# Turning two tiles of a last norm in front of the last matmul unit, and sharing its scaling between two engines

## The diff under test

The weighted copies go into the buffers act (even tiles) and rs (odd tiles), which are free by then, and no longer into full, which the squares use. Copies 0 and 1 are made right after the square of tile 6, and TensorE turns them in front of unit 7, the last one; copies 2 and 3 are made after the square of tile 7 and turned in front of the token sums. Scaling is shared: VectorE does the even tiles, ScalarE the odd ones, in five pieces of 128 columns. The eight units of the last third are written out rather than looped.

```diff
@@ -504,6 +504,7 @@
         pt_ready, pv_ready, o_ready, pz_ready = sem("pt_ready"), sem("pv_ready"), sem("o_ready"), sem("pz_ready")
         o_T, oT_ready, oT_out = sem("o_T"), sem("oT_ready"), sem("oT_out")
         stage_in = [sem("stage_in0"), sem("stage_in1")]
+        finb_ready = sem("finb_ready")
         fin_T, fin_ready, y_out = sem("fin_T"), sem("fin_ready"), sem("y_out")
 
 
@@ -708,7 +709,8 @@
 
             for f in range(2, KT + 1, 2):
                 c = slice((f - 2) * P, f * P)
-                sp.wait_ge(fin_ready, f)
+                sp.wait_ge(fin_ready, f // 2)
+                sp.wait_ge(finb_ready, f // 2)
                 sp.dma_start(y_prompt[0, 64:448, c].rearrange("(t p) c -> p t c", p=P), ytok[:, 1:4, c]).then_inc(y_out, 16)
                 sp.dma_start(y_sample[0, :, c], ytok[0:64, 0, c]).then_inc(y_out, 16)
                 sp.dma_start(y_prompt[0, 0:64, c], ytok[64:128, 0, c]).then_inc(y_out, 16)
@@ -933,6 +935,22 @@
                 act.activation(dst[:, m, 0:2 * half], src, ACT.Copy, scale=par[:, PC_NORM + KT * which + m:PC_NORM + KT * which + m + 1])\
                     .then_inc(xhi_ready, 1)
 
+            def gain(f):
+
+                if f >= 2:
+                    act.wait_ge(fin_T, PRIMED + f - 1)
+                act.activation(G["rs" if f % 2 else "act"][:, :], G["h"][:, f, :], ACT.Copy,
+                               scale=par[:, PC_NORM + KT * NORM_FINAL + f:PC_NORM + KT * NORM_FINAL + f + 1]).then_inc(sc_ready, 1)
+
+            def scale_back(f):
+
+                act.wait_ge(fin_T, PRIMED + f + 1)
+                for t in range(TILES):
+                    m = DENSE_ROWS[t]
+                    ins = act.activation(ytok[0:m, t, f * P:(f + 1) * P], bank(2 * (f % 4), P, m, at=t * P), ACT.Copy,
+                                         scale=rcol[0:m, t:t + 1])
+                ins.then_inc(finb_ready, 1)
+
             def ffn(slots, hh, b, last=False):
 
                 def gate_duo(i, n):
@@ -986,6 +1004,9 @@
                                 if not last:
                                     upper_g(xuh, m, NORM_MIX, G["h"][:, m, :])
                                 square(m)
+                                if last and m == 6:
+                                    gain(0)
+                                    gain(1)
                         st.dve.up(3 * KT)
 
             G = F1
@@ -1247,18 +1268,19 @@
                     upper_g(G["xbh"], m, NORM_FFN2, G["h"][:, m, :])
                     square(m)
             ffn((1, 0), xah, 4, last=True)
-            for f in range(KT):
-                if f == 2:
-                    act.wait_ge(ss_summed, roots.up())
-                    act.activation(rcol[:, 0:4], bank(7, 4, at=504), ACT.Sqrt, scale=1.0 / D, bias=epsb[:, 0:1])
-                    act.activation(rcol[0:64, 4:5], bank(7, 1, 64, at=508), ACT.Sqrt, scale=1.0 / D, bias=epsb[0:64, 0:1]).then_inc(root_ready, 1)
-                act.wait_ge(dve_free, PRIMED + 7 * KT + 2 * KT + f + 1)
-                if f < 2:
-                    act.wait_ge(sq_used, roots.n * (KT - 1) + KT - 2 + f)
-                else:
-                    act.wait_ge(fin_T, PRIMED + f - 1)
-                act.activation(G["full"][:, f % 2, :], G["h"][:, f, :], ACT.Copy,
-                               scale=par[:, PC_NORM + KT * NORM_FINAL + f:PC_NORM + KT * NORM_FINAL + f + 1]).then_inc(sc_ready, 1)
+            gain(2)
+            gain(3)
+            act.wait_ge(ss_summed, roots.up())
+            act.activation(rcol[:, 0:4], bank(7, 4, at=504), ACT.Sqrt, scale=1.0 / D, bias=epsb[:, 0:1])
+            act.activation(rcol[0:64, 4:5], bank(7, 1, 64, at=508), ACT.Sqrt, scale=1.0 / D, bias=epsb[0:64, 0:1]).then_inc(root_ready, 1)
+            gain(4)
+            gain(5)
+            act.wait_ge(rs_ready, roots())
+            for f in range(1, KT, 2):
+                scale_back(f)
+                if f + 5 < KT:
+                    gain(f + 5)
+                    gain(f + 6)
 
 
         @block.vector
@@ -1655,7 +1677,7 @@
             dve.reciprocal(rcol[:, 0:4], rcol[:, 0:4])
             dve.reciprocal(rcol[0:64, 4:5], rcol[0:64, 4:5]).then_inc(rs_ready, 1)
             dve.wait_ge(rs_ready, roots())
-            for f in range(KT):
+            for f in range(0, KT, 2):
                 dve.wait_ge(fin_T, PRIMED + f + 1)
                 pv = bank(2 * (f % 4), TILES * P).rearrange("p (t c) -> p t c", t=TILES)
                 dve.tensor_tensor(ytok[:, 0:4, f * P:(f + 1) * P], pv[:, 0:4, :],
@@ -1712,7 +1734,7 @@
                                     start=True, stop=True)
                 ins.then_inc(ss_summed, 1)
 
-            def ffn(slots, xh, xl, hh, hl, sums, opening=lambda at: None):
+            def ffn(slots, xh, xl, hh, hl, sums, opening=lambda at: None, closing=None):
 
                 def gate_duo(s, n, tiles_after=None, a_between=lambda at: None, b_between=lambda at: None):
                     duo_split()
@@ -1740,6 +1762,17 @@
                         for n, s in enumerate(slots):
                             gate_duo(s, n)
                     xr.up(nt)
+                    if closing is not None and t0 + nt == FF // P:
+                        for m in range(KT):
+                            if m % 2 == 0:
+                                duo_split()
+                            if m == KT - 1:
+                                closing()
+                            pe.wait_ge(x_ready, xr() - 1)
+                            pe.wait_ge(dve_free, st.dve(PRIMED - 1))
+                            unit(slots[m // 2 % 2], m % 2, hh, hl, nt, 2 * (m % 4), before_last=lambda: pe.wait_ge(x_ready, xr()))
+                            st.dve.up()
+                        continue
                     with looped(pe, 2, st.all(), [2, 0, 0, 4, 0, 4]) as i:
                         for n, s in enumerate(slots):
                             duo_split()
@@ -2025,24 +2058,34 @@
                         st.dve.up()
 
             xr.up(KT)
-            ffn((1, 0), G["xbh"], G["xbl"], xah, xal, (0, 1, 2, 4))
-            pe.wait_ge(dve_free, PRIMED + 9 * KT + 6)
-            for f in range(KT):
-                if f == 2:
-                    pe.wait_ge(ss_ready, roots.up())
-                    for t in range(TILES):
-                        m = DENSE_ROWS[t]
-                        ins = pe.matmul(bank(7, 1, m, at=504 + t), G["ss"][:, t * P:t * P + m], ones[:, 0:1], start=True, stop=True)
-                    ins.then_inc(ss_summed, 1)
+            def last_turn(f):
+
                 pe.wait_ge(sc_ready, KT + f + 1)
-                if f == 3:
-                    pe.wait_ge(root_ready, roots())
-                if f >= 4:
-                    pe.wait_ge(fin_ready, f - 3)
+                if f < 4:
+                    pe.wait_ge(dve_free, PRIMED + 9 * KT + 4 + f + 1)
+                elif f % 2:
+                    pe.wait_ge(finb_ready, (f - 5) // 2 + 1)
+                else:
+                    pe.wait_ge(fin_ready, (f - 4) // 2 + 1)
                 for t in range(TILES):
                     m = DENSE_ROWS[t]
-                    ins = turn(bank(2 * (f % 4), P, m, at=t * P), G["full"][:, f % 2, t * P:t * P + m])
+                    ins = turn(bank(2 * (f % 4), P, m, at=t * P), G["rs" if f % 2 else "act"][:, t * P:t * P + m])
                 ins.then_inc(fin_T, 1)
+
+            def first_turns():
+                last_turn(0)
+                last_turn(1)
+
+            ffn((1, 0), G["xbh"], G["xbl"], xah, xal, (0, 1, 2, 4), closing=first_turns)
+            last_turn(2)
+            last_turn(3)
+            pe.wait_ge(ss_ready, roots.up())
+            for t in range(TILES):
+                m = DENSE_ROWS[t]
+                ins = pe.matmul(bank(7, 1, m, at=504 + t), G["ss"][:, t * P:t * P + m], ones[:, 0:1], start=True, stop=True)
+            ins.then_inc(ss_summed, 1)
+            for f in range(4, KT):
+                last_turn(f)
 
 
 # ---- launch: one core; inputs and outputs as the reference has them ----
```

## What the kernel has to compute

```python
h = h + merged @ lw['w_out']
h = h + 0.5 * swiglu(rmsnorm(h, lw['norm_ffn2']), lw['ffn2_w_in'], lw['ffn2_w_out'])
...
def rmsnorm(x, g):
    xf = x.astype(jnp.float32)
    y = xf * lax.rsqrt(jnp.mean(xf * xf, axis=-1, keepdims=True) + EPS)
    return (y * g.astype(jnp.float32)).astype(x.dtype)
...
y_prompt = rmsnorm(hp[:, N_META:], norm_final)
y_sample = rmsnorm(hs, norm_final)
```

## Where the time went without the edit

| | |
|---|---|
| median of 3 runs | 2037.9 us (2036.96 to 2038.72) |
| profiled execution | 2038.52 us, span in the trace 2036.9 us |
| PE busy | 1981.3 us (97%) |
| DVE busy | 987.1 us (48%) |
| ACT busy | 754.2 us (37%) |
| POOL busy | 424.0 us (21%) |
| mean granted TensorE clock | 0.993 |

### One profiled run, no edit

How to read it: one execution, slowest core, us unless ns; L and a number is a source line. 1 busy time by engine, 2 the same in 40 slices (tenths; PEclk the granted TensorE clock), 3 DMA queues, 4 the chain that set the end, 5 groups by cost and what they waited for, 6 DMA issues and landing times. The chain is left out here.

```text
span 2036.9 us, 36874 instructions
## 1 busy us (share of the span) xinstructions
PE 1981.3 (97%) x14807; PEld 1930.6 (95%) x14807; DVE 987.1 (48%) x1713; ACT 754.2 (37%) x1362; POOL 424.0 (21%) x516
## 2 busy tenths in 40 slices
PE   6999999998999999999999999999999999999997
PEld 6999999997899989998999899999999999999997
DVE  4433342357873477347735772213454543343344
ACT  5221221245455545554555554433223322222123
POOL 1000000005644264415432643223110000000000
PEclk9999999999999999999999999999999999999998
DMA  5222223213325222522161215315433222222222
GB/s 155 67 87 74 82 83 83 72 57 110 94 86 174 66 67 74 176 64 81 60 196 44 81 60 168 100 58 154 130 111 107 84 83 85 81 82 86 80 67 62
DMA packets 226658, 190.04 MB, mean 93 GB/s; under 512 B 10881, under 2 KB 214977, under 8 KB 225377
## 3 DMA queue, kind: packets, MB, share of 16 engines
q1 hardware_dynamic: 221568, 173.76, 28.4%
q0 software_dynamic: 4416, 14.32, 2.3%
q10 hardware_dynamic: 544, 0.17, 0.0%
HBM read 168.89 MB, written 19.33 MB: 92 GB/s over the span
## 5 line engine op out<-in xcount | busy, mean ns | idle before, releaser
L1688 PE MATMUL ps<-xah,wh 128*128 128x296 f32 (+1 forms) x2336 | 516.9, 303 | 7.3 <-DVE xal L1293 4.3
L1688 PE MATMUL ps<-xah,wl 128*128 128x296 f32 (+1 forms) x2336 | 515.2, 302 | 0.0
L1688 PE MATMUL ps<-xal,wh 128*128 128x296 f32 (+1 forms) x2336 | 510.0, 300 | 0.0
L1688 PEld LDWEIGHTS ps<-xah,wh 128*128 128x128 f32 x2336 | 378.4, 190 | 8.7 <-DVE xal L1293 3.4
L1688 PEld LDWEIGHTS ps<-xal,wh 128*128 128x128 f32 x2336 | 379.8, 189 | 0.0
L1688 PEld LDWEIGHTS ps<-xah,wl 128*128 128x128 f32 x2336 | 377.4, 189 | 0.1
L797 POOL TENSOR_TENSOR wl<-raw,wh 128x512 fp32r<-128x512 f32 (+1 forms) x184 | 231.9, 1268 | 412.1 <-ACT wh L912 412.1
L1688 PE MATMUL ps<-xbl,wh 128*128 128x288 f32 (+1 forms) x1312 | 282.6, 297 | 0.0
L1688 PE MATMUL ps<-xbh,wh 128*128 128x288 f32 (+1 forms) x1312 | 281.1, 295 | 1.2 <-DVE xbl L1287 1.2
L1688 PE MATMUL ps<-xbh,wl 128*128 128x288 f32 (+1 forms) x1312 | 280.7, 295 | 0.0
L904 ACT ACTIVATE wh<-raw 128x2048 fp32r<-128x2048 f32 x84 | 160.1, 1906 | 243.8 <-PE ps L1688 243.8
(11 more groups left out here) (273 smaller groups left out, 2435.6 us busy)
## 6 DMA issues: line engine op xcount, KB each, us to landing
raw<-in_ffn_w_in_dram SPq DMA_DIRECT2D x88, 512.0 KB, 5.0
raw<-in_w_in_dram SPq DMA_DIRECT2D x80, 512.0 KB, 4.6
raw<-in_ffn_w_out_dram SPq DMA_DIRECT2D x32, 512.0 KB, 4.0
brow<-acs_rows SPq DMA_DIRECT2D x8, 1184.0 KB, 6.4
raw<-in_w_br_ssm_dram SPq DMA_DIRECT2D x16, 512.0 KB, 4.0
raw<-in_ffn_w_out_dram SPq DMA_DIRECT2D x16, 384.0 KB, 3.5
bias<-bias_rows SPq DMA_DIRECT2D x32, 160.0 KB, 5.0
os_spill<-yT SPq DMA_DIRECT2D x8, 592.0 KB, 3.0
```

The source lines that it names most:

```text
L1688: ins = pe.matmul(bank(b + a, half), w[:, slot, k, j * P:(j + 1) * P], x[:, k, a * half:(a + 1) * half], start=(k == 0 and w is wh and x i ...
```

## On the chip

New time over old: 1.0031, so close to no change.

| | before | changed |
|---|---|---|
| median | 2037.67 us (8 runs, 2035.73 to 2039.41) | 2044.7 us (8 runs, 2043.7 to 2046.17) |
| ratio to before | | 1.0031, 95% interval 1.0022 to 1.0039 |
| profiled execution, its span | 2038.52 us, 2036.9 us | 2043.7 us, 2042.0 us |
| mean granted clock of the profiled execution | 0.993 | 0.992 |

The medians lie 7.0 us apart; by the ratio the changed kernel is slower by 6.3 us, with an interval of 4.5 to 7.9 us (the ratio's, times 2037.67). The two profiled executions lie 5.1 us apart in their spans; the one of the changed kernel was the shortest of its eight runs.

What follows compares the result with a forecast made beforehand. TensorE was taken to set the pace until its last unit, then a serial tail of about 19 us ending in SyncE's stores. Added costs of 4.0 + 0.6 + 0.3 us, plus 1.2 for the clock, gave 2044.0 us, between 2041.8 and 2047.0.

Steps and rivals of the forecast that it cites:

- The main cause: In front of unit 7: TensorE waits for add, square and first copy, then does two turns; 4.0 us more.
- The second term: Before the first store: ScalarE makes copies 4 and 5 before scaling tile 1, so the first pair finishes 0.6 us later.
- The clock: In unit 7: a gap in front of it can make part of it run at half clock; 1.2 us.
- the step that the reciprocals come equally late after the last unit: Behind unit 7: copies, turns, sums and root stand as before, so the reciprocals' delay after it is unchanged.
- The rival that did not come: In the tail: ScalarE's copies hide, first stores start 5 us earlier after unit 7, time 2037.0; any faster result given 0.03.
- the store term: In the final stores: ScalarE's second pair of scaled tiles takes some 0.3 us longer than four stores.

## Review

### Why the prediction was right

The forecast was 2044.0 us, between 2041.8 and 2047.0, slower with a chance of 0.87; the measured median was 2044.7 us, a ratio of 1.0031 (1.0022 to 1.0039) to the kernel before, which is 6.3 us.

**The main cause: TensorE stands still in front of the last unit.** Unit 7 is the last of the eight units of 36 matmuls; a turn is TensorE's transposition of one feature tile, out of the weighted copy of it that ScalarE makes. It was predicted that the turns of tiles 0 and 1, put ahead of unit 7, would wait for copies that ScalarE makes only after unit 6's addition and square, and that unit 7, ready to run, would wait behind them: 4.0 us. Measured: 2.23 us of idle TensorE, then 1.43 us of turns; the additions of units 6 and 7 stand 8.44 us apart instead of 4.78, so 3.66 us. With only those two turns moved behind unit 7, the kernel came down from 6.3 us above the kernel before to about 1 (ratio 1.0005, interval 0.9996 to 1.0014). The term was 0.34 us too large: it let the first turn begin 2.4 us after unit 6's addition, as far as the first turn stood behind the last addition in the kernel before (2.43), and gave the two turns 1.6 us; they began after 2.20 us and took 1.43.

The mechanism is order. TensorE's work runs in program order, so a matmul that lacks nothing stands behind a turn that lacks its input: unit 7's first matmul began at 2015.60, behind the start of the last of the turns. The Trainium skill, "TensorE: Matmul & The Clock Gate", section "The mechanism", says that matmuls start and end in program order, without reordering; the trace agrees.

**The wait, not the turns.** With the same two turns inside unit 7, where their copies were ready, the stretch was 5.87 us: 1.09 us for the turns, and the wait gone. With the wait filled by sixteen matmuls whose results aren't used it stayed 8.44 us. So neither turning in the middle of a unit nor the clock makes the 3.66 us.

**The second term: a second scaler that isn't free.** Predicted: ScalarE makes copies 4 and 5 before it scales tile 1, so the first pair of finished tiles, and with it the first store, comes 0.6 us later; measured 0.57 (from the root of the token sums to the first store 3.08 against 2.51 us). Its 1.3 us for ScalarE's scaling of a tile doesn't follow from 0.82 us for 576 columns (640 columns would be 0.9), but 1.37 us was measured. Predicted: the second pair takes 0.3 us longer than four stores; measured 1.01 us between the first and the last store (10.30 against 9.29). That step was mis-sized. It named no wait of copy 7, but copy 7 waits for tile 5's turn out of the same buffer, and that turn waits for ScalarE's own scaling of tile 1 and took 1.30 us, at half clock. ScalarE's scaling of tile 3 sits behind copy 7, and the store queue stood idle for 1.30 us before the second pair. With VectorE alone scaling and the turns left where the change put them, both stretches went back (2.51 and 9.31 us). How much of the 1.01 us half clock makes is not shown, for no run with the shared scaling had that turn at full clock.

**The clock: a cost, but not where it was put.** The prediction took 1.2 us for part of unit 7 at half clock after the gap in front of it. That step failed: in both traces of the changed kernel unit 7 ran at full clock (1.00), 4.79 us long in the first, and the additions around it stood 8.44 and 8.42 us apart. Half clock (0.50) came behind it. From unit 7's addition to the root it was 5.50 and 6.17 us in the two traces and 5.10 in the kernel before. With the wait filled it was 4.66 us, and on this way the turns of tiles 2 and 3 took 1.43 us and the token sums 1.01, all at full clock; the changed kernel took 1.46 and 1.82 us for them in the first trace, 2.14 and 1.81 in the second. So the step that the reciprocals come equally late after the last unit failed too: at full clock the way was 0.44 us shorter than before, and half clock cost 0.84 and 1.51 us, which leaves 0.40 and 1.07 us more. That this comes near the 1.2 us put on unit 7 is luck. Nor is it shown that the wait in front of unit 7 brings the clock down sooner: with the two turns inside unit 7, and no wait in front of it, half clock came 2.5 us after its addition and the way to the root took 6.22 us. When the clock falls differs between executions of one kernel: 3.5 us after unit 7's addition in the first trace, 2.5 in the second. The Trainium skill, "TensorE: Matmul & The Clock Gate", section "What's actually happening", says of the rise to full clock that its point varies from run to run, because the chip's watching of activity isn't tied to the kernel's start; what these two traces show is a fall, and its place varied too.

**The rival that did not come.** The strongest way to the other side was that the turns, once out of the tail, would start the stores 5 us earlier after the last unit. They started 8.58 us after its addition, against 7.61 before. Taking two turns out of the tail couldn't help, for that time goes to the addition, the square and the copies of tiles 2 and 3, under which turns 0 and 1 fit without cost: with them back there the root came 4.66 us after unit 7's addition, and with them in front of unit 7 and the wait filled, also 4.66, both at full clock up to the root.

Sum by the stretches: predicted 4.0 + 0.6 + 0.3 + 1.2 = 6.1 us; measured 3.66 + 0.40 + 0.57 + 1.01 = 5.64 in the first trace, and 6.28 in the second. The wait and the first store were sized rightly; that the total fits so closely besides is luck, since the store term was 0.71 us too small and the 1.2 us stood for nothing in unit 7. Together the two edits that undo the wait and the shared scaling took the kernel to 0.9996 of the time before (0.9987 to 1.0005). The stretches account for what the ratios show, 6.3 us and, when the changed kernel was measured again, 5.9. What stays open is whether any of the 7.0 us between the first medians beyond that is more than spread, and how much of the 0.40 to 1.07 us belongs to the change, since where the clock falls varies.

### What to carry to other kernels

Before moving work ahead of an engine's last long block, ask when its inputs exist: if they come out of the block just finished through two other engines, the move turns a hidden chain into idle time of the engine that sets the pace. Put such work behind the block, where that engine waits anyway, or inside it, once the inputs are ready, at the price of its own time (1.09 us here). And before sharing a stage with a second engine, write down what that engine does in order: its share begins after what stands ahead of it, and one wait there holds up everything behind it.

### What the runs showed of the hardware

A gap of 2.23 us of idle TensorE, followed by 1.43 us of turns, didn't bring the granted clock down inside the following 4.79 us of matmuls in either trace; the same gap once more, behind unit 7, was followed by half clock 2.5 to 3.5 us after unit 7's addition. One gap alone, behind unit 7, was followed by it just as soon in one case, 2.5 us after the addition with the turns inside unit 7, and about 4.7 us after it in two, in the kernel before and with the wait filled. Ten matmuls of one column, each with its load of 128 x 128 weights, took 1.01 us at full clock and 1.82 at half, so even matmuls with next to no columns follow the clock. Five scalings of 128 columns from PSUM took ScalarE 1.37 us (1.3 was the estimate), against 0.77 us for one operation of 576 columns.
